# Score rows of 64 queries of two heads with 192 keys, values by halves of queries with a mixed high/low tile, and a new order of the first copies

## The chip, the cores and the metric
One Trainium2 chip, all 8 NeuronCores, each with its own 256 of the 2048 tokens and 128 tokens of halo before them; no core talks to another. The metric is the device time of the slowest core in microseconds. TensorE (PE) multiplies, VectorE (DVE), ScalarE (ACT) and GpSimd (POOL) do the element work, SyncE (SP) issues nearly all transfers.

## The reference, cut to what matters
A decoder layer with two token mixers: a gated short convolution, and sliding-window attention with 16 query heads of 64, 2 key/value heads and a learned sink logit per head; both are projected, gated, added, projected again and added to the input.

```python
h = rmsnorm(x, g_pre)
xc, bg, cg, zc, q, k, v, za, ga, gb = split(h @ w_in)      # 1024 -> 8448 columns
ua = silu(zc) * bg * conv3(cg * xc)
q, k = rope(q), rope(k)
# blocks of 128 queries against 256 keys: the block before and the own one
valid = (kj > qi) & (kj <= qi + 128)
m = max(max(logits), sink); p = exp(logits - m)
att = (p / (sum(p) + exp(sink - m))) @ v
ub = silu(za) * att
merged = sigmoid(ga) * (ua @ w_proj_conv) + sigmoid(gb) * (ub @ w_proj_attn)
out = x + rmsnorm(merged @ w_out, g_post)
```

A query sees exactly 128 of its 256 keys: 64 neighbouring queries together see 192.

## The kernel before, in words
Every matmul is made in float32r with operands split into a high part (rounded) and a low part (the rest): high x high, high x low and low x high. For each weight tile of 128 x 1024 ACT copies the high part (`w_hi`, helper `copy`, L624) and DVE subtracts it for the low part (`w_lo`, helper `minus`, L838). The weights come as 90 such tiles, "units", in 45 pairs; `w_raw` holds 3 pairs, `w_hi` and `w_lo` 5 units. The order of all work is written out by hand: each engine runs a loop over the unit number `now`, with the attention's pieces put at set distances.

TensorE's units are: 0 to 3 and 14 to 17 gate A, 4 and 5 keys and values, 6 to 13 queries, 18 to 49 the convolution (`CONV`, four per tile: two `feature_unit`s with 258 columns, L341, two `wide_unit`s, L355), 50 to 57 the attention gate, then gate B, the two projections and the output projection (`slab_unit`, L364).

Attention runs in 8 steps `u`, each for four heads (`UNIT_HEADS`) and one block of 128 queries. Step u begins at unit 20 + 4u (`scores_after`), and `behind` counts units from there:
- behind 0, PE `scores(u)`: per head two matmuls (high and low keys) of 128 queries by 256 keys into `s_ps`, two banks of PSUM. It waits until P's low part of step u-2 is out of the first of these banks (L470).
- behind 1, DVE `scale_scores`: scale, mask, row maxima (L934).
- behind 2, ACT `exps` with row sums (L688).
- behind 3, DVE `denominators`. POOL `join` (L1165): the previous block's 128 columns are added to the own block's; as each query sees each column in one of the two only, P is then 128 wide.
- behind 4, ACT `normalise` (L697).
- behind 7, PE `transpose_p` (L483), four heads into one bank `pt_flat`.
- behind 8, ACT `probs_hi` copies the high part `pt_hi`, DVE `probs_lo` subtracts for `pt_lo`, POOL `mask_parts` (L1177) multiplies each of the two by the mask of the keys that belong to the previous block.
- behind 9, PE `values(u)` (L500): four matmuls of 512 columns: own values by `pt_lo` and `pt_hi`, and the difference between the previous block's values and the own ones (`v_step`) by the masked low and high parts.
- behind 10, ACT `move_o` and DVE `add_o` (L958, L959) add the halves of the output into `att`.

At the start ACT and DVE alternate between the first input tiles (`input_squares`, `input_hi`, `input_norm`, `input_lo`) and the first weight units; PE's first slab is written out in pieces (`first_slab_high`, `first_slab_low_weights`, `first_slab_low_rows`). SP issues the first weights and inputs, waits for two units' low parts, then issues the next pair and the constants (four transfers, L302 to L306), then weight pairs as buffers come free.

## Time and profile before
| | us |
|---|---|
| median of 3 runs (lowest, highest) | 300.32 (299.57, 300.87) |
| the profiled execution | 299.93 |
| its span, slowest core (core 1) | 298.2 |
| spans of the eight cores | 296.5 to 298.2 |
| PE, DVE, ACT, POOL busy | 286.6, 239.4, 169.1, 48.6 |

The span goes from the first to the last instruction of the core. A busy TensorE is one with a matmul in flight: matmuls overlap in the records, so what one costs in a stream is the distance from one start to the next, not its duration. In the timeline, rows that repeat are merged (x4): first start, time from there to the end of the last, and the count. In brackets stands how long the engine was idle before, and who released it.

### The profile page before, as it was taken

How to read it: one execution, taken by the hardware profiler on the slowest of the kernel's cores; microseconds unless marked ns; L12 is line 12 of the kernel's file. 1: busy time of each engine (PE TensorE's matmuls, PEld its weight loads, DVE VectorE, ACT ScalarE, POOL GpSimd, SP SyncE). 2: the span in 40 equal slices, each digit the busy share in tenths (PEclk: the TensorE clock that was granted, in tenths of full speed). 3: DMA queues.
4: the chain of work that ended last, by engine and by line, in shares of the span. 5: the costliest groups of instructions: out<-in, count | busy, mean ns of one | idle time of the engine just before them, and what ended most of it. 6: DMA issues, size and time to landing. Idle time of an engine off the chain costs nothing.

```text
span 298.2 us, 4360 instructions; the slowest of 8 cores (296.5 to 298.2 us)
## 1 busy us (share of the span) xinstructions
PE 286.6 (96%) x1625; PEld 249.6 (84%) x1625; DVE 239.4 (80%) x392; ACT 169.1 (57%) x294; POOL 48.6 (16%) x46
## 2 busy tenths in 40 slices
PE   4899999999999999999999999999999999999992
PEld 2779988879999999999998988887888888888881
DVE  1587767998899899999999999999996647746625
ACT  2668636546575748476565766855984344443320
POOL 1100040000010525060514243221000000000001
PEclk9799999999999999999999999999999999999997
DMA  6998652473635343344535444444468764453003
GB/s 121 338 311 259 252 171 116 162 258 142 215 134 216 141 143 141 144 157 144 202 129 211 144 147 141 141 144 141 158 259 268 221 221 155 145 207 129 2 0 143
DMA packets 8517, 51.23 MB, mean 172 GB/s; under 512 B 1328, under 2 KB 1456, under 8 KB 2864
## 3 DMA queue, kind: packets, MB, share of 16 engines
q1 hardware_dynamic: 8352, 50.95, 49.4%
q8 instruction: 13, 0.21, 0.3%
q14 instruction: 8, 0.07, 0.1%
q10 hardware_dynamic: 144, 0.00, 0.0%
HBM read 49.90 MB, written 1.05 MB: 171 GB/s over the span
## 4 chain that ended last, share of the span: by engine, by line
PE 52%; DVE 36%; issue 6%; DMA 2%; ACT 1%; POOL 1%; DVEq 0%; POOLq 0%; ACTq 0%
PE ring_ps L364 27%; DVE w_lo L838 13%; PE side_ps L364 7%; PE ring_ps L341 6%; PE ring_ps L355 4%; PE ring_ps L441 3%; DVE prob L934 3%; DMA gpre_cols<-g_pre 2%; DVE conv_y L979 2%; DVE conv_y L975 2%; DVE pt_lo L838 2%; DVE att L835 2%; DVE conv L963 1%; DVE conv L835 1%; DVE zc L963 1%
## 5 line engine op out<-in xcount | busy, mean ns | idle before, releaser
L624 ACT ACTIVATE w_hi<-w_raw 128x1024 fp32r<-128x1024 f32 x90 | 93.7, 1054 | 62.5 <-PE ring_ps L364 34.1
L838 DVE TENSOR_TENSOR w_lo<-w_raw,w_hi 128x1024 fp32r<-128x1024 f32 x90 | 115.9, 1302 | 14.7 <-ACT w_hi L624 14.3
L355 PE MATMUL ring_ps<-h_both,w_hi 128*128 128x512 f32 x192 | 69.7, 400 | 0.0
L364 PE MATMUL ring_ps<-w_hi,h_both 128*128 128x512 f32 x176 | 55.8, 392 | 0.0
L355 PE MATMUL ring_ps<-h_both,w_lo 128*128 128x256 f32 x192 | 49.9, 280 | 0.0
L341 PE MATMUL ring_ps<-h_both,w_hi 128*128 128x258 f32 x256 | 46.1, 282 | 0.0
L355 PEld LDWEIGHTS ring_ps<-h_both,w_hi 128*128 128x128 f32 x192 | 35.8, 188 | 6.7
L341 PEld LDWEIGHTS ring_ps<-h_both,w_hi 128*128 128x128 f32 x256 | 39.4, 188 | 0.3
L364 PEld LDWEIGHTS ring_ps<-w_hi,h_both 128*128 128x128 f32 x176 | 33.0, 188 | 6.8
L355 PEld LDWEIGHTS ring_ps<-h_both,w_lo 128*128 128x128 f32 x192 | 36.3, 189 | 1.4
L341 PE MATMUL ring_ps<-h_both,w_lo 128*128 128x258 f32 x128 | 36.1, 282 | 0.0
L364 PE MATMUL ring_ps<-w_lo,h_both 128*128 128x512 f32 x88 | 34.3, 390 | 0.0
L1165 POOL TENSOR_TENSOR prob<-prob 128x512 f32<-128x512 f32 x8 | 11.7, 1462 | 101.9 <-ACT sinkd L690 101.9
L341 PEld LDWEIGHTS ring_ps<-h_both,w_lo 128*128 128x128 f32 x128 | 24.1, 188 | 0.3
L364 PE MATMUL side_ps<-w_hi,h_both 128*128 128x512 f32 x64 | 20.4, 393 | 0.0
L364 PE MATMUL ring_ps<-w_hi,qu 128*128 128x512 f32 x64 | 20.0, 389 | 0.0
L688 ACT ACTIVATE prob<-prob,negmax 128x256 f32<-128x256 f32 x32 | 15.9, 499 | 6.9 <-DVE negmax L941 6.9
L364 PEld LDWEIGHTS ring_ps<-w_lo,h_both 128*128 128x128 f32 x88 | 16.5, 188 | 3.3
L1177 POOL TENSOR_TENSOR pt_lo<-pt_lo,mask 128x512 fp32r<-128x512 f32 x8 | 18.2, 2278 | 2.6 <-DVE pt_lo L838 2.6
L1183 POOL TENSOR_TENSOR y_left<-y_mean,eps 128x1 f32<-128x1 f32 x2 | 0.4, 189 | 85.0 <-ACT conv L761 85.0
L364 PEld LDWEIGHTS ring_ps<-w_hi,qu 128*128 128x128 f32 x64 | 12.0, 188 | 2.5
L364 PEld LDWEIGHTS side_ps<-w_hi,h_both 128*128 128x128 f32 x64 | 12.0, 188 | 2.5
(133 smaller groups left out, 435.5 us busy)
## 6 DMA issues: line engine op xcount, KB each, us to landing
w_raw<-weights SPq DMA_DIRECT2D x44, 1024.0 KB, 5.1
x_rows<-x SPq DMA_DIRECT2D x2, 512.0 KB, 7.8
w_raw<-weights SPq DMA_DIRECT2D x2, 512.0 KB, 9.4
out<-zc SPq DMA_DIRECT2D x4, 256.0 KB, 2.1
zc<-x SPq DMA_DIRECT2D x1, 512.0 KB, 14.2
prob<-g_post SPq DMA_DIRECT2D x1, 512.0 KB, 7.3
mask<-masks SPq DMA_DIRECT2D x1, 384.0 KB, 7.2
rope<-tables SPq DMA_DIRECT2D x1, 192.0 KB, 6.2
```

Of the source, the lines that this page charges most:

```text
L341: ins = nc.tensor.matmul(dst, w[:, kt, :], moving[:, kt, cols], start=kt == 0 and n == 0, stop=kt == KT - 1 and n == 2)
L355: ins = nc.tensor.matmul(dst, w, moving, start=kt == 0 and n == 0, stop=kt == KT - 1 and n == 1)
L364: ins = nc.tensor.matmul(dst, left[:, kt, cols], w[:, a, :], start=kt == 0 and n == 0, stop=kt == KT - 1 and n == 2)
L441: ins = nc.tensor.matmul(dst, left[:, kt, token_cols(t)], w[:, a, :], start=kt == 0 and m == 0, stop=kt == KT - 1 and m == 2)
L624: return nc.scalar.activation(dst, src, ACT.Copy)
L688: nc.scalar.activation(prob[:, k, head, :], prob[:, k, head, :], ACT.Exp, bias=negmax[:, k, head:head + 1], accum_out=rowsum[:, k, head:he ...
L835: return nc.vector.tensor_tensor(dst, a, b, ALU.mult)
L838: return nc.vector.tensor_tensor(dst, a, b, ALU.subtract)
L934: ins = nc.vector.tensor_tensor_reduce(out=prob[:, k, head, :], in0=s_ps[:, head, :], in1=mask[:, b, :], scale=HD ** -0.5, scalar=sink[:, ...
L963: return nc.vector.tensor_reduce(dst, bank_parts(use), mybir.AxisListType.X, ALU.add)
L1165: nc.gpsimd.tensor_tensor(prob[:, k, :, 0:P], prob[:, k, :, 0:P], prob[:, k, :, P:2 * P], ALU.add)\
L1177: nc.gpsimd.tensor_tensor(part[:, PREV, :, :], f32(part[:, JOINED, :, :]), sees, ALU.mult)\
```

## The change
The 128 queries of a block are taken as two halves of 64. A row of 128 partitions holds 64 queries of two heads, and such a row needs 192 keys only (`SPAN`), so four rows m (two halves by two pairs of heads) replace the four heads.
- `scores`: eight matmuls of 192 columns instead of 256; `qu` is laid out by halves for it (`q_rows`, written by `q_hi` and `q_lo`).
- masks, row maxima, exponentials on 192 columns; the sinks are laid out for the rows (`sink_rows`); the mask comes by four transfers and the key mask by two (`N_CONSTS` 9 instead of 4).
- `join`: two operations of 2 x 64 columns instead of one of 4 x 128.
- `probs_hi`: ACT first makes two copies of 64 partitions x 256 columns into the lower half of a tile `pt_mixed`, then `pt_hi` as before. `probs_lo`: `pt_lo` as before, then two subtractions of 64 x 256 into the upper half of `pt_mixed`; after these it signals `pt_parted`, for which `scores`, `transpose_p` and POOL now wait.
- POOL `mask_mixed`: one operation on `pt_mixed` (512 elements per partition) instead of two on `pt_hi` and `pt_lo`.
- `values`: per half of queries three matmuls of 256 columns (low part and high part by a base of values, `v_base` or `vv`, and the mixed tile by the step, `v_step` of that half) instead of four of 512. `v_base` is made by ACT (`values_base`), `v_step` in eight pieces by ACT and DVE.
- the start: ACT does `input_hi(0, 0)` ahead of `weights_hi(0)` and `input_hi(0, 1)` after `weights_hi(1)`; DVE in the same way; PE takes `first_slab_low_rows(0, 0)` ahead of `first_slab_low_weights(0, 0)`.

```diff
             def scores(u):
...
                 if u > 1:
-                    pe.wait_ge(pt_lo_ready, u - 1)
+                    pe.wait_ge(pt_parted, u - 1)
                 pe.wait_ge(q_ready, TT * (g // 2) + b + 1)
-                for head in range(UNIT_HEADS):
+                for m in range(UNIT_HEADS):
+                    half, pair = divmod(m, 2)
+                    heads, first = UNIT_HEADS * g + 2 * pair, b * P + half * HR
                     for part in (1, 0):
-                        ins = nc.tensor.matmul(s_ps[:, head, :], qu[:, UNIT_HEADS * g + head, token_cols(b)],
-                                               kk[:, g // 2, part, b * P:(b + 2) * P], start=part == 1, stop=part == 0)
+                        ins = nc.tensor.matmul(s_ps[:, m, 0:SPAN],
+                                               q_rows[:, 2 * b + half, heads:heads + 2, :].rearrange("p h n -> p (h n)"),
+                                               kk[:, g // 2, part, first:first + SPAN], start=part == 1, stop=part == 0)
...
             def values(u):
...
-                for n in range(4):
-                    side, pt = (JOINED, PREV)[n // 2], (pt_lo, pt_hi)[n % 2]
-                    v = vv[:, b + 1, g // 2, :] if side == JOINED else v_step[:, b, g // 2, :]
-                    if n == 2:
-                        pe.wait_ge(pt_masked, 2 * u + 2)
-                    ins = nc.tensor.matmul(o_flat, v, pt[:, side, :, :].rearrange("p h n -> p (h n)"),
-                                           start=n == 0, stop=n == 3)
+                for half, v in enumerate((v_base[:, b, g // 2, :], vv[:, b + 1, g // 2, :])):
+                    cols = half_rows(half)
+                    nc.tensor.matmul(o_flat[:, cols], v, pt_lo_flat[:, cols], start=True, stop=False)
+                    nc.tensor.matmul(o_flat[:, cols], v, pt_hi_flat[:, cols], start=False, stop=False)
+                    pe.wait_ge(mixed_ready, u + 1)
+                    ins = nc.tensor.matmul(o_flat[:, cols], v_step[:, half, b, g // 2, :], mixed_flat[:, cols],
+                                           start=False, stop=True)
...
             def probs_hi(u):
                 act.wait_ge(pt_transposed, u + 1)
                 if u > 0:
                     act.wait_ge(o_ready, u)
+                for half in range(2):
+                    copy(mixed_flat[half_keys(0), half_rows(half)], pt_flat[half_keys(half), half_rows(half)])
                 copy(pt_hi_flat, pt_flat).then_inc(pt_hi_ready, 1)
...
             act.dma_start(gpre_cols[:, :], g_pre).then_inc(gpre_loaded, 16)
             input_squares(TILE_ORDER[0])
+            input_hi(0, 0)
             weights_hi(0)
-            for half in range(2):
-                input_hi(0, half)
             input_squares(TILE_ORDER[1])
             weights_hi(1)
+            input_hi(0, 1)
...
             def probs_lo(u):
                 dve.wait_ge(pt_hi_ready, u + 1)
                 minus(pt_lo_flat, pt_flat, f32(pt_hi_flat)).then_inc(pt_lo_ready, 1)
+                for half in range(2):
+                    keys, cols = half_keys(half), half_rows(half)
+                    ins = minus(mixed_flat[half_keys(1), cols], pt_flat[keys, cols], f32(pt_hi_flat[keys, cols]))
+                ins.then_inc(pt_parted, 1)
...
-            def mask_parts(u):
-
-                sees = mask[:, BLOCKS, 0:P].unsqueeze(1).broadcast_to([P, UNIT_HEADS, P])
+            def mask_mixed(u):
+
                 if u == 0:
                     pool.wait_ge(consts_loaded, N_CONSTS)
-                if u > 0:
-                    pool.wait_ge(o_ready, u)
-                for part, ready in ((pt_hi, pt_hi_ready), (pt_lo, pt_lo_ready)):
-                    pool.wait_ge(ready, u + 1)
-                    nc.gpsimd.tensor_tensor(part[:, PREV, :, :], f32(part[:, JOINED, :, :]), sees, ALU.mult)\
-                        .then_inc(pt_masked, 1)
+                pool.wait_ge(pt_parted, u + 1)
+                blocks = pt_mixed[:, :, :, :].rearrange("p a h n -> p (a h) n")
+                nc.gpsimd.tensor_tensor(blocks, f32(blocks),
+                                        in_front[:, :].unsqueeze(1).broadcast_to([P, 2 * UNIT_HEADS, HR]), ALU.mult)\
+                    .then_inc(mixed_ready, 1)
```

## Rows read from the trace of the kernel before

**Rows 1.** The page: busy time of each engine, and the chain by engine.
```profile
PE 286.6 (96%) x1625; PEld 249.6 (84%) x1625; DVE 239.4 (80%) x392; ACT 169.1 (57%) x294; POOL 48.6 (16%) x46
...
PE 52%; DVE 36%; issue 6%; DMA 2%; ACT 1%; POOL 1%; DVEq 0%; POOLq 0%; ACTq 0%
```

**Rows 2.** Windows (length, busy per engine with counts, clock, DMA share, GB/s); one wait.
```profile
20.70:70.50 49.80, 49.62 (x264) 42.41 (x263) 40.42 (x62) 29.26 (x38) 4.45 (x4) 1.00 0.55 194
...
117.10:130.80 13.70, 13.70 (x97) 12.77 (x96) 13.38 (x30) 8.99 (x23) 4.86 (x4) 1.00 0.42 155
...
PEld side_ps L500 <- POOL pt_lo L1177: 0.7, 1, 0.7
```

**Rows 3.** Timeline of one step, TensorE and its weight loads: start, length, what.
```profile
128.62 0.60 PE L483 MATMUL side_ps<-ident,prob 128*128 128x128 f32 x4
131.88 1.12 PE L473 MATMUL side_ps<-kk,qu 128*128 128x256 f32 x8
135.67 0.40 PE L500 MATMUL side_ps<-pt_lo,vv 128*128 128x512 f32 x1
...
136.37 0.39 PE L500 MATMUL side_ps<-pt_hi,v_step 128*128 128x512 f32 x1
...
128.52 0.46 PEld L483 LDWEIGHTS side_ps<-ident,prob 128*128 128x128 f32 x4
```

**Rows 4.** Timeline of the same step, ScalarE.
```profile
129.25 0.60 ACT L624 ACTIVATE pt_hi<-side_ps 128x512 fp32r<-128x512 f32 x1 [0.66 <-PE side_ps L483]
...
137.01 0.77 ACT L624 ACTIVATE otmp<-side_ps 64x256 f32<-64x256 f32 x2
```

**Rows 5.** Timeline of the same step, VectorE.
```profile
127.27 0.41 DVE L958 TENSOR_TENSOR att<-side_ps,otmp 64x256 f32<-64x256 f32 x1
127.69 0.43 DVE L959 TENSOR_TENSOR att<-side_ps,otmp 64x256 f32<-64x256 f32 x1
...
129.93 0.18 DVE L948 RECIPROCAL rden<-denom 128x4 f32<-128x4 f32 x1
130.14 0.69 DVE L838 TENSOR_TENSOR pt_lo<-side_ps,pt_hi 128x512 fp32r<-128x512 f32 x1
130.75 1.64 DVE L838 TENSOR_TENSOR w_lo<-w_raw,w_hi 128x1024 fp32r<-128x1024 f32 x1
...
132.76 0.95 DVE L975 TENSOR_SCALAR conv_y<-conv_u,taps 128x256 f32<-128x256 f32 x1
```

**Rows 6.** Two tiles' instructions: duration ns least/median/most, first and last start.
```profile
L838 DVE TENSOR_TENSOR w_lo<-w_raw,w_hi x90: 1194/1219/2318, 10.7 to 281.3; 128x1024 fp32r<-128x1024 f32 x90
...
L975 DVE TENSOR_SCALAR conv_y<-conv_u,taps x8: 353/954/958, 79.9 to 173.9; 128x256 f32<-128x256 f32 x8
```

**Rows 7.** Timeline, GpSimd: the second mask of that step and of the last.
```profile
131.26 2.30 POOL L1177 TENSOR_TENSOR pt_lo<-pt_lo,mask 128x512 fp32r<-128x512 f32 x1
...
200.47 2.21 POOL L1177 TENSOR_TENSOR pt_lo<-pt_lo,mask 128x512 fp32r<-128x512 f32 x1 [1.96 <-DVE pt_lo L838]
```

**Rows 8.** Timeline of the last step (u = 7), TensorE and VectorE.
```profile
202.07 0.39 PE L500 MATMUL side_ps<-pt_hi,vv 128*128 128x512 f32 x1
202.73 0.50 PE L500 MATMUL side_ps<-pt_lo,v_step 128*128 128x512 f32 x1 [0.27 <-POOL pt_lo L1177]
203.07 0.40 PE L500 MATMUL side_ps<-pt_hi,v_step 128*128 128x512 f32 x1
...
197.36 1.70 DVE L835 TENSOR_TENSOR gates<-gates 128x512 f32<-128x512 f32 x1
...
199.71 0.68 DVE L838 TENSOR_TENSOR pt_lo<-side_ps,pt_hi 128x512 fp32r<-128x512 f32 x1
```

**Rows 9.** Timeline of the start, ScalarE and the DMA issues of SyncE.
```profile
11.49 0.60 ACT L624 ACTIVATE h_both<-side_ps 128x512 fp32r<-128x512 f32 x1 [0.95 <-PE side_ps L398]
...
12.88 1.05 ACT L649 ACTIVATE gates<-x_rows 128x1024 f32<-128x1024 f32 x1
...
18.87 0.62 SPq L306 DMA_DIRECT2D mask<-masks  x1
```

154 lines of the change are left out of this document (103 added, 51 removed).

## The prediction

> **What bounds the kernel now.** I read the page from the top: busy times, then the slices. TensorE is busy 286.6 of 298.2 us [rows 1], outside the start and the last slice all the time, with the granted clock at 1.00, its upper level (2.4 GHz), in both stretches shown [rows 2]. So what TensorE issues, and what it waits for, is the time. Second, the chain of waits: 52% PE but 36% DVE [rows 1]. DVE has no spare time in the attention stretch (13.38 of 13.70 us in one period of four units [rows 2]), yet the longest wait of TensorE's queue on another engine's attention work is one of 0.7 us [rows 2]. A period is one attention step: transposes of P, scores of a later step, values of an earlier one, around four weight units.
>
> Third, the timeline of one period, engine by engine, because the change alters a hand-over in it. Transposes start 128.62 to 128.95 (four, 0.108 apart); ACT copies pt_hi 129.25 to 129.85; DVE makes pt_lo 130.14 to 130.83; the scores of the step after next, which wait for pt_lo (they overwrite its bank), start at 131.88 [rows 3 to 5]. That is 1.0 us of cover. The reader is to see that the scores stand one wide unit behind the transposes, and everything between them and pt_lo must fit in 2.63 us from 129.25.
>
> **Values (L500).** Before, four matmuls of 512 columns per step, (136.37 - 135.67)/3 = 0.233 us apart [rows 3], 0.93 us. After, six of 256 columns. The score matmuls, 256 wide with a weight load each, come (1.12 - 0.28)/7 = 0.120 apart [rows 3]: 0.72 us. Gain 0.21 x 8 steps = 1.7 us, all on TensorE's path (two column halves, so the third and sixth read the mixed tile and wait for its mask).
>
> **Scores (L473).** 64 matmuls go from 256 to 192 columns. No row shows such a width in this format. By slope, (0.233 - 0.120)/256 us a column, 64 columns are 0.028: 0.092 us each, a gain of 1.8 us. The other end is 0, if what paces them is not columns. The transposes stream 128 columns and still come 0.108 apart, as do their weight loads, (0.46 - 0.14)/3 = 0.107 [rows 3]: a floor set by loading 128 weight columns. I take 0.108 from that nearest row: 0.012 x 64 = 0.8 us; 0 and 1.8 are kept for the range.
> The Trainium skill, page "TensorE: Matmul & The Clock Gate", section "LDWEIGHTS (loading the stationary operand)", makes a weight load cost its columns at 1.2 GHz, 107 ns for 128; the trace's 0.107 agrees. The same page's section "Back-to-back issue gap" gives columns at 2.4 GHz plus 2.5 ns, 82.5 ns for 192, and by it the scores would gain 2.4 us; at 256 columns it says 109 ns where the row shows 120, so I don't go by it.
>
> **P's low part and the new wait.** ACT now makes two copies into the mixed tile (64 partitions x 256) before pt_hi, and DVE makes two subtractions of that size after pt_lo; scores, transposes and GpSimd wait for the last (pt_parted). The nearest rows: ACT's pair of 64x256 copies of otmp takes 0.77, so 0.40 from one to the next [rows 4]; DVE's pair L958 and L959 starts 0.42 apart and the second takes 0.43 [rows 5]. Then: ACT 129.25 + 0.40 + 0.40 + 0.60 = pt_hi ready 130.65; DVE, free since 130.11, starts pt_lo 130.68, is through it at 131.38, with the first mixed half at 131.80, the second at 132.23. TensorE loses some 0.17 more at such a release: the last mask ends 202.68, 0.38 after the third value matmul was due (202.30), but that one begins 202.73 and the next 0.34 later instead of 0.23, 0.54 in all [rows 7, 8]. So 132.40. The scores were due at 131.88. So the cover of 1.0 is gone and 0.52 is waited, for u = 2 to 7 (scores(u) waits for step u-2): 6 x 0.52 = 3.1 us. Bounds: if the 64-partition operations overlap by 0.08 as pt_lo and w_lo do (ACT 0.30, DVE 0.34 each) the wait is about 0.06, 0.4 us in all; if they cost 0.05 more each, 0.75, 4.5 us in all.
>
> **GpSimd and its cover.** Two masks per step, the second of 2.30 [rows 7], become one of the same 512 elements; the join goes from 512 elements to two times 128. DVE is blocked by these today: in the period w_lo takes 1.64 once beside the mask and as much once beside the join, where 1.22 is its median, and conv_y 0.95 where 0.35 is its minimum [rows 5, 6]: 0.42 + 0.42 + 0.60, some 1.4 us a period. After, w_lo goes in first behind the mixed halves, the mask ends about 1.15 after w_lo (as today: 133.56 against 132.39 [rows 5, 7]), near 134.5, and values need it near 136.4: hidden. DVE's work in a period: 13.4 - 1.4 + 0.84 (mixed) - 0.3 (narrower maxima, an estimate: 64 of 256 columns of 4 x 0.4 us would be 0.4 at most) = 12.5, with 0.6 of conv_y and 0.2 to 0.4 of joins still blocked, 13.4; the period is 13.70 - 0.31 + 0.52 = 13.9. DVE holds, by half a us. If it didn't, TensorE would wait for that difference each period.
> The last step stalls today, 0.43 + 0.11, for the second mask [rows 8]. There DVE's 1.70 product no longer stands behind a mask (0.69 is what an operation of its size takes in the rows): pt_lo moves from 199.71 to 198.70, mixed halves end 200.24, w_lo 201.38, mask 202.53, restart 202.70; the third matmul is now due at 202.07 - 0.23 + 0.24 = 202.08. Wait 0.62 for 0.54: +0.1 (bounds -0.5 and +1.0).
>
> **Loads and copies at the start.** ACT's input_hi(0, 0) now stands ahead of w_hi(0), which hid in the idle time before it: 11.49, then w_hi 12.00 to 13.06 (1.05), squares from 12.97 instead of 12.88 [rows 9], w_hi(1) as much later; the copy put behind w_hi(1) falls into ACT's wait for the second tile's transposes. The first slab that waits for w_hi(1) is 0.1 late and with it all: +0.1 (bounds -0.3, +0.6: where weights land early, the 0.6 copy no longer covers). DVE's moved subtraction, 0.69, goes ahead of work that TensorE takes up a slab later; DVE has 9.4 of the 49.8 us after the start free [rows 2]. On SP's queue one mask load becomes six issues, near 0.62 each from 18.87 [rows 9]: the last leaves near 22.6, and the next weight pair behind it some 2 us late; TensorE takes it four units on, and the same 9.4 us of DVE cover it and constants that come late: nothing. v_base, four small step parts, sink rows: ACT is busy 8.99 of 13.70 us there [rows 2], DVE adds some 0.7 once: nothing.
>
> **Sum**: -1.7 - 0.8 + 3.1 + 0.1 + 0.1 = +0.8. The profiled execution took 299.93 (span 298.2), to 300.7; the median of the runs is 300.32, 0.4 above it, so 301.1 us.
>
> **Rivals.**
> A, the chain stays covered: the small operations overlap, pt_parted comes before 131.9. For: unequal neighbours on DVE do overlap (pt_lo ends 130.83, w_lo starts 130.75 [rows 5]). Against: both 64-partition pairs in the rows don't. Sum without the 3.1: 298.0.
> B, slower by far: a float32r matmul under 256 columns does not run at one pass. For: nothing in this kernel is below 256 in that format, so nothing shows that it does. Against: 256 and 512 show one pass, (0.233 - 0.120) for 256 columns. A pass of 192 columns is 0.085 by that slope; four would make 0.092 + 3 x 0.085 = 0.347 a matmul: 64 x (0.347 - 0.108) = +15.3, 316.4 us; it decides as soon as a second pass is needed (+4.4).
> The Trainium skill, page "FP8 and Floating Point Precision", lists true FP32 as four passes through the array and reduced-precision FP32 as truncated to FP22; which of the two a narrow float32r takes, the trace does not show.
> C, slower: DVE becomes the bound; its period comes to 14.2 because the mixed parts and GpSimd's joins collide. For: 13.38 of 13.70 now. Against: TensorE never waits for w_lo there. 0.3 x 7 = +2.1: 303.2.
>
> **Numbers.** Forecast 0.53, A 0.20, B 0.17, C 0.10. About 0.5% (1.5 us, 298.8 to 301.8) is what a measurement tells from no change. Of the forecast's 0.53, own range 299.6 to 302.8, 0.03 falls faster, 0.33 same, 0.17 slower. Faster 0.03 + 0.20 = 0.23; same 0.33; slower 0.17 + 0.17 + 0.10 = 0.44. The range 297.6 to 304.3 holds the forecast, A and C with the bounds of the unknown terms (-3.9 to +4.4, cut a little below) and leaves B out.
>
> **What would show it.** TensorE waiting before the first score matmul of steps 2 to 7, half a us each, released by DVE's mixed subtraction; ACT's pt_hi starting 0.8 after the transposes' release; score matmuls 0.108 apart (0.092 or 0.120 shift the sum by 1 us, 0.18 or more is B); value matmuls 0.12 apart; GpSimd's mask near 1.3 plus what w_lo blocks. No wait before the scores makes it A, and wrong by 3 us.

## The result, and the profile after

The changed kernel takes 303.70 us (median of four runs, 302.35 to 304.54), the kernel before 299.94 (four runs of that comparison): a ratio of 1.0118 with a 95% interval from 1.0083 to 1.0152. So it is slower, by 3.8 us. The prediction said 301.1, and slower as the likeliest of the three signs; the time lies in its whole range of 297.6 to 304.3, near the upper end, and 0.9 above the forecast's own range of 299.6 to 302.8.

A median is that of the slowest of eight cores. In the profiled executions the mean of the eight spans is 297.1 us before and 300.1 after, so +3.0; over all four executions of the changed kernel it is 299.9, against 297.2 over those of the kernel before that ran beside the experiments, so +2.8. The rest is the slowest core's distance from the mean, in the profiled executions 1.1 us before and 2.4 after, in the four executions of the changed kernel 0.6 to 2.5. Most of it arises ahead of the first squares: in the changed kernel's profile the cores reach the scores of step 0 at 77.4 to 81.3 us, but 72.2 to 73.6 us after their first squares. The account below explains the 2.8. Five of the experiments (the high parts first, the pair twice at two places, the widths, ScalarE's mixed keys) ran with a granted clock of 0.83 to 0.87 on one die, so of these the other die's steps (cores 0 to 3) are compared and not the times, and of two others (the pair behind the release, the first copies as before) the executions with a lowered clock, two of three and one of four, are left out.

From the page of the changed kernel (slowest core; the line under section 4 is the chain of waits by engine):

```profile
span 302.5 us, 4434 instructions; the slowest of 8 cores (298.7 to 302.5 us)
PE 286.9 (95%) x1641; PEld 249.1 (82%) x1641; DVE 237.8 (79%) x413; ACT 174.5 (58%) x315; POOL 34.4 (11%) x46
PE 74%; DVE 15%; issue 3%; ACT 3%; DMA 2%; POOL 1%; DVEq 0%; POOLq 0%; ACTq 0%
```

Against [rows 1]: TensorE is busy as long as before (286.9 against 286.6 us), in a span that is 4.3 us longer. GpSimd falls from 48.6 to 34.4 us. VectorE, which makes 16 more subtractions, falls from 239.4 to 237.8. What TensorE (PE, and PEld for its weight loads) waits for stands in the list of waits (us in total, times, longest); the last of these four lines is a wait of VectorE.

```profile
PEld side_ps L509 <- issue: 3.7, 6, 0.6
PEld side_ps L538 <- POOL pt_mixed L1245: 1.9, 2, 1.5
PEld side_ps L493 <- issue: 1.0, 1, 1.0
DVE pt_lo L891 <- ACT pt_hi L662: 3.6, 6, 1.5
```

The first line is new: the scores, six times, about 0.6 each. For its releaser the trace names "issue", that is, nothing it can show; what the scores wait for is left to the experiments. The second line was one wait of the last step before and is now two, up to 1.5 us. The third, at the transposes of q, was 0.6 before. The fourth, VectorE's wait for the high parts, was a single one of 0.7 before. In time order one of the waits of the first line looks so (start, duration, engine, line, tiles):

```profile
133.93 0.39 PE L389 MATMUL ring_ps<-h_both,w_hi 128*128 128x512 f32 x1
134.61 0.41 PEld L509 LDWEIGHTS side_ps<-kk,qu 128*128 128x128 f32 x3 [0.60 <-issue]
134.64 0.55 PE L509 MATMUL side_ps<-kk,qu 128*128 128x192 f32 x3 [0.31 <-issue]
```

The last wide matmul starts 133.93 and the scores 134.64, where 0.24 is what such a matmul needs: 0.47 lost here, 0.49 in the mean of the steps. Another 0.08 goes right behind: after the wait the second score matmul starts 0.165 after the first, and without a wait 0.088 (steps 0 and 1, and the kernels below that don't wait). Together a wait costs 0.57. The operations on the mixed tile, by engine (duration min/median/max, first and last start):

```profile
L662 ACT ACTIVATE pt_mixed<-side_ps x16: 357/380/383, 103.6 to 201.0; 64x256 fp32r<-64x256 f32 x16
L891 DVE TENSOR_TENSOR pt_mixed<-side_ps,pt_hi x16: 417/423/429, 105.8 to 204.3; 64x256 fp32r<-64x256 f32 x16
L1245 POOL TENSOR_TENSOR pt_mixed<-pt_mixed,in_front x8: 2272/2338/2350, 106.8 to 204.8; 128x512 fp32r<-128x512 f32 x8
```

Two copies of 0.38 and two subtractions of 0.42 per step now stand between the transposes of P and the release of their bank: 1.60 us, against the cover of 1.0 in [rows 3 to 5].

### The profile page after: what moved, and what is told of

The parts are those of the page before. It is cut to its first block, busy times and chain, and to the rows that moved or that the text cites. A ratio compares the mean times of both kernels' runs of the same rounds, so it can differ in the third digit from the quotient of the medians.

```text
span 302.5 us, 4434 instructions; the slowest of 8 cores (298.7 to 302.5 us)
## 1 busy us (share of the span) xinstructions
PE 286.9 (95%) x1641; PEld 249.1 (82%) x1641; DVE 237.8 (79%) x413; ACT 174.5 (58%) x315; POOL 34.4 (11%) x46
## 4 chain that ended last, share of the span: by engine, by line
PE 74%; DVE 15%; issue 3%; ACT 3%; DMA 2%; POOL 1%; DVEq 0%; POOLq 0%; ACTq 0%
PE ring_ps L398 27%; PE ring_ps L375 15%; PE ring_ps L389 13%; PE side_ps L398 7%; DVE w_lo L891 5%; PE ring_ps L475 3%; PE side_ps L509 2%; DMA gpre_cols<-g_pre 2%; DVE att L888 2%; DVE gates L1029 1%; PE side_ps L520 1%; DVE pt_mixed L891 1%; POOL pt_mixed L1245 1%; DVE qu L891 1%; DVE kk L891 1%
## 5 line engine op out<-in xcount | busy, mean ns | idle before, releaser
L891 DVE TENSOR_TENSOR w_lo<-w_raw,w_hi 128x1024 fp32r<-128x1024 f32 x90 | 110.7, 1243 | 15.7 <-ACT w_hi L662 14.9
L1245 POOL TENSOR_TENSOR pt_mixed<-pt_mixed,in_front 128x512 fp32r<-128x512 f32 x8 | 18.6, 2327 | 37.3 <-DVE pt_mixed L891 37.3
L737 ACT ACTIVATE prob<-prob,negmax 128x192 f32<-128x192 f32 x32 | 14.2, 446 | 10.1 <-DVE negmax L1002 10.1
L1236 POOL TENSOR_TENSOR prob<-prob 128x128 f32<-128x128 f32 x16 | 8.0, 523 | 101.4 <-ACT sinkd L739 101.4
L398 PE MATMUL ring_ps<-w_hi,ua_lo 128*128 128x512 f32 x32 | 12.6, 394 | 0.0
```

The lines of the kernel that those rows point to most:

```text
L398: ins = nc.tensor.matmul(dst, left[:, kt, cols], w[:, a, :], start=kt == 0 and n == 0, stop=kt == KT - 1 and n == 2)
L737: nc.scalar.activation(prob[:, k, m, 0:SPAN], prob[:, k, m, 0:SPAN], ACT.Exp, bias=negmax[:, k, m:m + 1], accum_out=rowsum[:, k, m:m + 1])
L891: return nc.vector.tensor_tensor(dst, a, b, ALU.subtract)
L1236: nc.gpsimd.tensor_tensor(prob[:, k, rows, kept], prob[:, k, rows, kept], prob[:, k, rows, other], ALU.add).then_inc(joined, 1)
L1245: nc.gpsimd.tensor_tensor(blocks, f32(blocks), in_front[:, :].unsqueeze(1).broadcast_to([P, 2 * UNIT_HEADS, HR]), ALU.mult)\
```

## The experiments

In what follows "a step" is the time from the first score matmul of one attention step to that of the next, in the middle of the attention stretch (steps 3 to 6), read from each trace and within 0.05 us the same on every core compared: 13.70 before, 13.96 after. "Theory 1", "rival 2" and so on are those of the expectation that stands above each result. "Mean span" is the mean of the cores' spans of the profiled execution.

**The bank freed at the low parts.**

```diff
-                for half in range(2):                      # ScalarE, probs_hi
-                    copy(mixed_flat[half_keys(0), half_rows(half)], pt_flat[half_keys(half), half_rows(half)])
                 copy(pt_hi_flat, pt_flat).then_inc(pt_hi_ready, 1)
+                act.wait_ge(pt_hi_ready, u + 1)
+                for half in range(2):
+                    ins = copy(mixed_flat[half_keys(0), half_rows(half)],
+                               f32(pt_hi_flat[half_keys(half), half_rows(half)]))
+                ins.then_inc(pt_topped, 1)                 # GpSimd's mask waits for it too
...
                 minus(pt_lo_flat, pt_flat, f32(pt_hi_flat)).then_inc(pt_lo_ready, 1)   # VectorE, probs_lo
+                dve.wait_ge(pt_lo_ready, u + 1)
...
-                    ins = minus(mixed_flat[half_keys(1), cols], pt_flat[keys, cols], f32(pt_hi_flat[keys, cols]))
+                    ins = nc.vector.tensor_copy(mixed_flat[half_keys(1), cols], f32(pt_lo_flat[keys, cols]))
...
-                    pe.wait_ge(pt_parted, u - 1)           # TensorE: scores; the transposes likewise
+                    pe.wait_ge(pt_lo_ready, u - 1)
...
+                pool.wait_ge(pt_topped, u + 1)             # GpSimd: mask_mixed
```

> The changed kernel, but the PSUM bank of the transposed probabilities is freed as soon as their low parts are cut off: ScalarE copies the high parts first and makes its half of the mixed keys out of them afterwards, VectorE makes its half of the mixed keys as copies of the low parts in SBUF, and the scores and the transposes of probabilities wait for the low parts, as in the kernel before. Theory 1 (the chain through the bank: high parts, low parts, two more subtractions, then the scores' weight load): the wait ahead of the scores of steps 2 to 7, 0.54 to 0.60 us each, goes, since the bank is free some 0.85 us (the pair) and 0.6 us (ScalarE's two copies) earlier: -3.4 us, and the mask of the last two steps starts some 0.5 us earlier: 299.5 us (299.0 to 300.3) where the changed kernel takes 303.7. Rival 2 (VectorE's or ScalarE's whole work sets the pace, and the waits only show it): both engines still carry nearly the same work, so 302.8 to 304. Rival 3 (the scores of 64 rows and two heads or their weight loads are themselves slower): the waits go and the time stays over 302.

Measured: 298.04 us (297.62 to 298.76), ratio to the kernel before 0.9927 (0.9906 to 0.9947), mean span 295.8. The list of waits of this kernel has no line for the scores. For the values it has one line, where the changed kernel has two waits:

```profile
PEld side_ps L539 <- POOL pt_mixed L1251: 1.0, 1, 1.0
```

Its two kinds of mixed operations (min/median/max, first and last start):

```profile
L663 ACT ACTIVATE pt_mixed<-pt_hi x16: 416/417/421, 103.1 to 196.4; 64x256 fp32r<-64x256 f32 x16
L1021 DVE CAST pt_mixed<-pt_lo x16: 286/290/293, 103.8 to 198.9; 64x256 fp32r<-64x256 f32 x16
```

A step falls from 13.96 to 13.38 us: 0.58, and six of them are 3.5 of the 4.3 us by which the mean span falls; the last two steps give 1.0 (0.5 expected). The direction and the place are theory 1's; the time came out 1.5 below what it gave (and under its 299.0 to 300.3), 0.5 of it at the last steps and most of the rest the slowest core's distance from the mean, which is 1.2 here and was 2.4. So the waits were for the bank, and rival 3 (slow scores) is out: without the waits the step is 0.32 below the kernel before. Whether the bank's chain or VectorE's load made them, this run can't say, for it relieved both: the copies are 0.13 us shorter each than the subtractions.

**The high parts first.** ScalarE's half alone of that edit: the pair of subtractions and its place stay.

> The changed kernel, but ScalarE copies the high parts first and makes its half of the mixed keys out of them in SBUF afterwards; VectorE's pair of subtractions still reads the bank and still stands ahead of its release. This takes ScalarE's two copies of 0.38 us (0.76 together) out of the chain and nothing else. Theory 1: the waits of 0.54 to 0.60 us ahead of the scores need 0.57 of these 0.76 us, so they go, with 0.2 us of cover left: about -3.4, and -0.7 at the last two steps' mask: 299.6 us (298.8 to 300.3), as near as can be told to the kernel that frees the bank at the low parts, less its 0.5 at the last steps. Rival (only the two subtractions are what the scores wait for, and ScalarE's part is hidden anyway, since VectorE reaches the low parts later than the high parts are ready): the waits stay at 0.5 us, and the time stays over 302.5.

Measured: a step of 13.52 us where 13.38 would be all of it (the six waits shrink to four of at most 0.3):

```profile
PEld side_ps L510 <- issue: 0.9, 4, 0.3
PEld side_ps L539 <- POOL pt_mixed L1250: 1.9, 2, 1.5
DVE pt_lo L895 <- ACT pt_hi L663: 0.6, 1, 0.6
```

So ScalarE's two copies were in the chain, but 0.44 of the 0.58 went and not all, and the last two waits didn't move at all, where theory 1 gave 0.7. VectorE waits for the high parts once, at step 0, and no longer at each step: something other than ScalarE sets its pace. The next runs show what.

**The pair twice, in the chain.**

```diff
                 minus(pt_lo_flat, pt_flat, f32(pt_hi_flat)).then_inc(pt_lo_ready, 1)
+                for half in range(2):
+                    minus(otmp[half_keys(half), :, :].rearrange("p t n -> p (t n)"),
+                          pt_flat[half_keys(half), half_rows(half)], f32(pt_hi_flat[half_keys(half), half_rows(half)]))
```

> The changed kernel with two more subtractions of the same kind as the mixed pair (64x256, one operand from the same PSUM bank, results not used) on VectorE ahead of the pair, between the low parts and the release of the bank. They take 0.42 us each, 0.85 together. Theory 1 (the chain through the bank): each wait of the scores ahead of steps 2 to 7 grows from 0.54-0.60 to about 1.4 us: +5.1, and the masks of the last steps start 0.85 us later each: +0.8 to +1.7; 309.5 us (308.5 to 311) where the changed kernel took 303.7. Rival 2 (VectorE's whole work sets the pace): +0.85 for all of the eight steps, +6.8, or nothing where it is idle; that is too near to theory 1 and is told apart by the next run. Rival 3 (the scores' wait is for something else than the bank): 304 or less.

**The pair twice, elsewhere.** The same work at the end of the addition of a step's outputs.

```diff
                                                by_half(otmp[rows, :, :]))
+                for half in range(2):
+                    extra = otmp[half_keys(half), :, :].rearrange("p t n -> p (t n)")
+                    ins = minus(extra, o_flat[half_keys(half), half_rows(half)], extra)
                 ins.then_inc(o_added, 1)
```

> The changed kernel with the same two extra subtractions (64x256, one operand from PSUM, results not used) on VectorE, but behind the addition of a step's outputs into the attention, outside the chain that frees the bank of the transposed probabilities. Theory 1: VectorE stays some 6 us ahead of PE, so the steps cost nothing more; at most the last two steps' mask comes later where the additions stand ahead of the low parts: 303.5 to 305.0 us. Rival 2 (VectorE's whole work sets the pace): +6.8 us, 310.

Measured: a step of 14.69 with the pair in the chain (+0.73), and 14.43 with the pair elsewhere (+0.47, where theory 1 said nothing). The 0.73 is what the chain grew by: the subtractions that free the bank end 4.37 us after the first transpose starts and ended at 3.63 in the changed kernel, 0.74 more and not 0.85, as the first extra subtraction starts 0.08 before pt_lo's ends. The scores' waits of the two, and VectorE's for the high parts, in that order:

```profile
PEld side_ps L509 <- issue: 8.2, 6, 1.4
DVE pt_lo L891 <- ACT pt_hi L662: 3.6, 6, 1.4
```

```profile
PEld side_ps L509 <- issue: 6.1, 6, 1.2
DVE pt_lo L891 <- ACT pt_hi L662: 1.4, 1, 1.4
```

The second was a miss. My "elsewhere" stands in VectorE's order right ahead of the low parts: zc's sum, a product, the additions, w_lo, the denominators, pt_lo. VectorE waited 0.44 us for the high parts there; the extra work used that up and made them 0.4 late. That can be read as a place in the chain, or as VectorE being full. The next run decides.

**The pair behind the release.**

```diff
                 ins.then_inc(pt_parted, 1)
+                for half in range(2):
+                    ins = minus(conv_y[half_keys(half), :], mask_flat[half_keys(half), 0:T], mask_flat[half_keys(half), T:2 * T])
+                ins.then_inc(extra_done, 1)
+                dve.wait_ge(extra_done, u + 1)
```

> The changed kernel with two extra subtractions of 64x256 (both operands in SBUF, results not used) on VectorE directly behind the pair that releases the bank, and a short wait for their end. The earlier run had its two extra subtractions ahead of the low parts in VectorE's order (behind the addition of the outputs, after the wait for PE's unit): there they were in the chain after all, and cost 0.47 us a step: 0.85 less the 0.44 us for which VectorE waited for the high parts. Theory 1 (what counts is VectorE's work between the wait for PE's unit and the release of the bank): behind the release the same work costs the steps nothing, the six waits of the scores stay at 0.54 to 0.60 us and a step of the steady stretch takes 13.96 us as in the changed kernel; mean span within 0.8 of 300.1 (the masks of the last two steps can move by some tenths, since two operands in SBUF hold GpSimd's mask up). Rival 2 (VectorE's whole work sets the pace): a step takes 14.4 to 14.8 us, mean span 304 or more.

Measured: a step of 15.00 us, mean span 309.1 in one execution. Theory 1 as I had put it is wrong. Rival 2 is right, and gave too little (14.4 to 14.8): the work is behind the release and costs all the same, more than its own 0.85. The timeline of VectorE says why:

```profile
147.79 1.86 DVE L893 TENSOR_TENSOR conv_y<-mask 64x256 f32<-64x256 f32 x2
149.68 1.22 DVE L893 TENSOR_TENSOR w_lo<-w_raw,w_hi 128x1024 fp32r<-128x1024 f32 x1
150.93 0.43 DVE L890 TENSOR_TENSOR conv_u<-ring_ps,conv_c 128x258 f32<-128x258 f32 x1
151.40 0.35 DVE L1047 TENSOR_SCALAR conv_y<-conv_u,taps 128x256 f32<-128x256 f32 x1
```

The two extra subtractions, with both operands in SBUF, took 1.86 us, 0.42 and 1.44: GpSimd's mask is recorded beside them, from 147.83 to 149.35. The conv_y product behind them, 0.82 in the changed kernel at this place, beside the mask's end, then took 0.35. So the step got 1.86 - 0.47 = 1.39 us of work, of which 1.04 shows: VectorE had some 0.4 to spare.

**VectorE's budget.** Now one table settles it. Each fence is the stretch of about three steps of core 0 in one kernel: the columns are the stretch, its length, and busy us (times) of PE, PEld, DVE, ACT and POOL, the granted clock, the DMA share and GB/s. Before, after, the bank freed at the low parts:

```profile
130.70:171.80 41.10, 41.10 (x290) 38.33 (x290) 40.14 (x85) 27.00 (x64) 14.54 (x10) 1.00 0.42 154
```

```profile
132.20:174.00 41.80, 40.75 (x296) 37.89 (x295) 39.29 (x91) 28.27 (x69) 9.56 (x10) 1.00 0.43 152
```

```profile
130.50:170.70 40.20, 40.20 (x297) 38.05 (x296) 38.74 (x91) 28.91 (x70) 9.49 (x9) 1.00 0.43 158
```

The pair in the chain, elsewhere, behind the release; the high parts first:

```profile
135.10:179.20 44.10, 40.85 (x296) 37.97 (x295) 41.58 (x97) 28.26 (x69) 9.66 (x9) 1.00 0.41 145
```

```profile
132.90:176.20 43.30, 40.84 (x296) 38.00 (x296) 41.93 (x97) 28.66 (x70) 9.67 (x10) 1.00 0.42 146
```

```profile
133.80:179.00 45.20, 40.95 (x297) 38.08 (x297) 43.73 (x97) 28.38 (x70) 7.33 (x10) 1.00 0.38 140
```

```profile
130.50:171.20 40.70, 40.70 (x296) 37.99 (x294) 39.41 (x91) 28.85 (x71) 9.49 (x9) 1.00 0.43 156
```

Take length less DVE, over three: VectorE is not busy for 0.84 us a step after, and for 0.84 with the pair in the chain; in both it waits for the high parts at six steps. With the pair elsewhere it is 0.46, behind the release 0.49, with the high parts first 0.43; in these VectorE waits for the high parts once, at step 0, and for no one in the stretch. So 0.43 to 0.49 is what the small gaps between its own 30 to 32 operations take, and VectorE is the bound in these three. To add 0.45 to their busy time again would give back their own length and tests nothing. Two other readings test it:

- With the high parts first, VectorE's work is that of the changed kernel (39.41 against 39.29) and nothing holds it up. From step 2 on the steps take 13.38, 13.45, 13.57, 13.56 and 13.57 us: first TensorE's pace, then, as VectorE falls behind, VectorE's. For the changed kernel's work the busy time and the gaps give 13.10 + 0.45 = 13.55.
- The changed kernel then has 0.84 - 0.45 = 0.39 us a step to spare. The 1.39 behind the release should cost 1.00 and costs 1.04; the 0.85 elsewhere should cost 0.46 and costs 0.47.

So three limits stand close together in the changed kernel: the loop through the bank 13.96, VectorE 13.55, TensorE's own work 13.38 (the step of the kernel with the bank freed; the last experiment tests it). The changed kernel is bound by the loop. With the pair in the chain both grow and the loop stays ahead.

In the kernel before, VectorE has 0.32 us a step in which it isn't busy, with 28 operations, and waits for no one in the stretch either: it had nothing to spare, and 13.70 alone doesn't say which engine set it. That the 0.32 between 13.70 and 13.38 is TensorE's is read from its matmuls, from the start of each to the start of the next: the values take 0.93 us a step before and 0.71 with the bank freed, the scores 0.96 and 0.87, together 0.30.

**The values of the last two steps a unit later.**

```diff
-                    if behind == 9:
+                    if behind == 9 + (u >= STEPS - 2):        # TensorE: values
...
+                attention(unit)                               # TensorE, in the loop over gate B
...
-                    if behind == 10:
+                    if behind == 10 + (u >= STEPS - 2):       # ScalarE: move_o; VectorE: add_o
```

> The changed kernel, but the values of steps 6 and 7, the move of their outputs and the addition into the attention stand one unit of the weight ring later, so that the mask's 2.30 us and VectorE's backlog lie beside one more unit of PE's work. Theory 1: the waits ahead of the last matmuls of the values (0.47 us at step 6 and 1.54 us at step 7) go and nothing takes their place: -2.0 us, 301.7 us (301.2 to 302.3) where the changed kernel takes 303.7; in the profile no wait of the values for the mask is left. Rival: the attention columns of step 7 are then late for the features that follow, or the moved additions delay VectorE's gates, and the wait comes back behind them: 303 to 304.5.

Measured: 301.90 us, ratio 1.0061 (1.0038 to 1.0084), mean span 298.8, a step of 13.96 as in the changed kernel. The mask's waits are gone from the list, and the time is what theory 1 gave, but partly by luck: in their place, in the last stretch of attention, stands

```profile
PEld ring_ps L398 <- DVE gates L1030: 1.3, 1, 1.3
```

and in time order, on TensorE:

```profile
205.69 0.50 PE L398 MATMUL ring_ps<-w_hi,h_both 128*128 128x512 f32 x1 [0.85 <-DVE gates L1030]
```

TensorE waits some 1.0 us for a ring bank that VectorE has not yet summed. From the scores of step 7 to TensorE's first transposes of the merged gates the kernel gains 0.86 us on the changed one instead of 2.0 (the rest of the mean span's 1.35 is an earlier start in this execution; over four executions each it is 1.1). So of the last steps' 2.0 us about half is gone, and half comes back as a wait for VectorE, which is behind with its work there. The rival was half right.

**Both: the bank freed at the low parts, and the late values.**

> The bank freed at the low parts and the values of steps 6 and 7 a unit later, together. Theory: both gains add up, since they are at different places: -3.4 (six waits of the scores) and -2.0 (two waits of the values) from 303.7: 298.3 us (297.7 to 299.0), that is 1.6 us under the kernel before (299.9), which is what the narrower matmuls gave by themselves (values -1.6, scores -0.5, less 0.4 at the transposes of q). Rival (some of the cost is none of these waits, but lost in the matmuls or spread over the engines): 299.5 or more.

Measured: 297.04 us (296.86 to 297.66), ratio 0.9893 (0.9876 to 0.9910), mean span 294.8; 1.3 below the 298.3 expected and under its range. The mean span falls by 5.3 where 5.4 was expected, so here too the difference is mostly the slowest core's distance. TensorE waits for neither the mask nor that ring bank any more; VectorE's work is also 0.2 us a step less (39.29 against 38.74 in three steps). From the scores of step 7 to the first transposes of the merged gates it takes 78.2 us, where the kernel before takes 79.3 and the changed one 80.2. It beats both kernels. The bank freed at the low parts does so by itself (0.9927): the change pays once what it added to the chain is taken out of it. The late values could serve the kernel before as well, whose last step waits 0.54 for the mask [rows 8]; no run tried that.

**The first copies as before.** ScalarE's, VectorE's and TensorE's order at the start is that of the kernel before.

> The changed kernel with the first copies, subtractions and first low-part matmuls in the order of the kernel before. Theory 1 (the split of the first copies is worth nearly nothing, as the stretch from the first squares to the third unit was 14.4, 13.9 and 14.1 us after and 14.1, 14.3 and 14.6 us before): within 0.5 us of the changed kernel, 303.2 to 304.2 us. Rival (the new order of the start has made the slowest core later, and with it a part of the 3.8 us of the medians): 0.7 to 1.5 us faster, about 302.6. Rival 2 (the new start was a gain that the rest has hidden): 304.3 or more.

Measured: 303.76 us (302.92 to 304.79, three executions), ratio 1.0117 (1.0086 to 1.0148), as good as the changed kernel's 1.0118. From the first squares to the scores of step 0 it takes 73.6 us in the mean of the cores, the changed kernel 73.3, the kernel before 73.2; between the cores of one execution this stretch differs by 0.8 to 2.4. Theory 1: the split is worth nothing that can be told, and the medians' 3.8 us don't come from there.

**The widths.**

```diff
                 pe.wait_ge(q_ready, TT * (g // 2) + b + 1)
+                width = (64, 96, 128, 160, 192, 224, 256, 240)[u]
+                for _ in range(24):
+                    nc.tensor.matmul(s_ps[:, 0, 0:width], qu[:, UNIT_HEADS * g, 0:P], kk[:, g // 2, 0, 0:width],
+                                     start=True, stop=True)
```

> The changed kernel with 24 more matmuls of one kind ahead of the scores of each step, all with the same weights of 128 columns, into the bank that the scores then write anew: 64, 96, 128, 160, 192, 224, 256 and 240 columns wide at steps 0 to 7. It measures what a matmul of this kind takes by its width, start to start. Prediction's pricing: 0.093 at 192 columns from the two bounds of its rows (0.080 by width alone, 0.108 taken), 0.120 at 256, and one pass at every width. Theory 1 (time goes by the width with a fixed part, and below some width the weight load of the next matmul is what bounds it): 256 near 0.120, 192 near 0.093 to 0.112, and a floor under which 64 to 128 columns all take the same. Rival (float32r of less than 256 columns goes in more passes): 192 takes 0.2 us or more. The whole takes about 24 x (0.06 to 0.12) more per step, some 19 us in all, on a chain that then covers the waits of the bank, so the time of the whole tells nothing.

Measured on TensorE's timeline (core 0): each group of 24 and what follows it, at widths of 64, 128, 192 and 256.

```profile
78.77 2.76 PE L507 MATMUL side_ps<-kk,qu 128*128 128x64 f32 x24
81.36 0.78 PE L513 MATMUL side_ps<-kk,qu 128*128 128x192 f32 x5
...
109.54 2.87 PE L507 MATMUL side_ps<-kk,qu 128*128 128x128 f32 x24 [0.30 <-issue]
112.24 1.09 PE L513 MATMUL side_ps<-kk,qu 128*128 128x192 f32 x8
...
142.76 2.89 PE L507 MATMUL side_ps<-kk,qu 128*128 128x192 f32 x24 [0.36 <-issue]
145.49 1.06 PE L513 MATMUL side_ps<-kk,qu 128*128 128x192 f32 x8
...
176.05 3.12 PE L507 MATMUL side_ps<-kk,qu 128*128 128x256 f32 x24 [0.35 <-issue]
179.00 1.04 PE L513 MATMUL side_ps<-kk,qu 128*128 128x192 f32 x8
```

Start to start that is 2.59, 2.70, 2.73 and 2.95 us for 24: 0.108, 0.113, 0.114 and 0.123 each. The median distance within a group is 0.111 to 0.113 at each of the seven widths from 64 to 240, and 0.120 at 256. So 192 columns take no second pass (rival B of the prediction is out), and there is a floor of 0.112 that doesn't go with the columns. That it is the weight load ahead of each matmul is the likeliest reading, but no run varied the weights. (The expectation gives 0.080 as the prediction's price by width alone; the prediction has 0.092.) The Trainium skill, page "TensorE: Matmul & The Clock Gate", section "LDWEIGHTS (loading the stationary operand)", has 128 weight columns take 107 ns, and the floor is 5 ns above that. The Trainium skill's same page, section "Back-to-back issue gap", has a sustained stream of loads and matmuls of 128 columns at some 81 ns each, and this stream takes 112. The formula that the prediction sets aside stands there for a single matmul by itself, not for such a stream.

**The scores wide again,** on the version with both edits: each score matmul computes 256 columns, of which 192 are read.

```diff
-                    nc.tensor.matmul(s_ps[:, m, 0:SPAN], ..., kk[:, g // 2, part, first:first + SPAN], ...)
+                    nc.tensor.matmul(s_ps[:, m, :], ..., kk[:, g // 2, part, b * P:(b + 2) * P], ...)
```

> The version with the bank freed at the low parts and the late values (mean span of its cores 294.84 us, 13.38 us a step in the steady stretch), but every score matmul computes 256 columns again, of which 192 are read. This undoes the narrower scores alone. By the prediction's term (0.120 against 0.108 us, eight matmuls a step): +0.1 us a step, +0.8 in all. Its other bound, by width alone (0.080): +0.3 a step, +2.6. The steady step went from 13.70 to 13.38 where no wait is left; the values account for 0.20 of these 0.32 (0.93 to 0.72 predicted), so +0.10 to +0.12 a step is expected: mean span 295.7 (295.4 to 296.1). Rival (the narrower scores give nothing, the weight load bounds both): no difference.

Measured, in one execution: a step of 13.44 against 13.38, +0.06, as eight matmuls at 0.120 instead of 0.112 give, where 0.10 to 0.12 was expected; mean span 295.0, +0.1, which is within what two executions differ by and under the 295.4 to 296.1 expected. So the narrower scores give about half of what was expected. Of the 0.32 us by which the step falls below the kernel before without the waits, this leaves 0.26 for the values, which by their starts give 0.22, and whatever else TensorE lost.

**The sinks' copies later,** on the version with both edits. In every kernel with the changed code VectorE stands idle before the second rotation of q; in the kernel before it doesn't (there one starts 0.80 after the last, here 1.21). The changed kernel, VectorE and then TensorE at the transposes of q that wait for it:

```profile
53.84 0.69 DVE L952 TENSOR_TENSOR att<-att 128x512 f32<-128x512 f32 x1
55.05 1.35 DVE L888 TENSOR_TENSOR att<-ring_ps,rope 128x512 f32<-128x512 f32 x3 [0.52 <-DVE att L952]
69.08 0.63 PE L493 MATMUL side_ps<-ident,conv 128*128 128x128 f32 x4 [0.59 <-DVE qu L891]
```

```diff
-            for rows in range(2):                                # ahead of unit Q
-                ins = nc.vector.tensor_copy(sink_rows[half_keys(rows), :], sink[half_keys(rows), rows:HEADS:2])
-            ins.then_inc(sinks_ready, 1)
...
+                if now == CONV + 2:                              # the same three lines, behind steps_lo(0)
```

> The version with the bank freed at the low parts and the late values, but the two small copies that stack the sinks' columns on VectorE stand behind the base of unit 20 instead of ahead of unit 6: the instructions of VectorE up to there are two fewer. It asks where VectorE's idle 0.46 us ahead of the second rotation comes from, which every kernel with the changed code shows at the same instruction (and the kernel before does not), and with it the 0.41 us by which PE waits longer at the transposes of q. Theory 1 (it hangs on where the instruction stands in VectorE's stream, as when its next instructions are fetched): the gap moves to another instruction or goes, and 0 to 0.4 us are gained: mean span 294.4 to 294.9. Rival (it waits for something that the changed order of PE or ScalarE makes late): the gap stays at the same instruction with 0.46 us, and the time is that of the version, 297.0.

The same places of this kernel:

```profile
51.05 0.69 DVE L957 TENSOR_TENSOR att<-att 128x512 f32<-128x512 f32 x1
51.85 1.02 DVE L893 TENSOR_TENSOR att<-ring_ps,rope 128x512 f32<-128x512 f32 x2
65.87 0.52 PE L494 MATMUL side_ps<-ident,conv 128*128 128x128 f32 x3 [0.19 <-DVE qu L896]
```

The gap (0.52 in these rows, not the 0.46 of the expectation) is gone, on all cores and without another in its place (0.80 from start to start), and TensorE's wait falls from 0.59 to 0.19; in the kernel before it was 0.18. Mean span 294.4 (-0.45; over all executions 294.2 against 294.6); the median, 297.33 with a ratio of 0.9893 (0.9852 to 0.9933), can't tell it from the version's 297.04. The run changed nothing that the rotation reads, only how many instructions stand ahead of it, so the idle time seems to hang on the instruction's place in VectorE's stream. What happens there no view names, and it stays open.

**ScalarE makes all of the mixed keys,** on that last version, to see what bounds it.

```diff
+                act.wait_ge(pt_lo_ready, u + 1)                  # ScalarE, behind its own half
+                for half in range(2):
+                    ins = copy(mixed_flat[half_keys(1), half_rows(half)], f32(pt_lo_flat[half_keys(half), half_rows(half)]))
                 ins.then_inc(pt_topped, 1)
...
-                    ins = nc.vector.tensor_copy(mixed_flat[half_keys(1), cols], f32(pt_lo_flat[keys, cols]))   # VectorE
```

> The last version (bank freed at the low parts, late values, sinks' copies later), but ScalarE makes the other half of the mixed keys too, as copies of the low parts in SBUF once they are there: VectorE loses its two copies of 0.29 us a step, ScalarE, busy for 9.6 us of a step of 13.4, gains two of 0.42 us. It asks what bounds the steady step of that version, 13.38 us, where PE waits for nothing and VectorE is busy for 12.91 us of it. The runs with extra work on VectorE had 0.43 to 0.49 us a step in which it wasn't busy although nothing held it, so VectorE alone needs 12.91 + 0.45 = 13.36 us. Theory 1 (PE bounds it): the step stays at 13.38 us, mean span 294.4 as before, time 297.0 (296.4 to 297.6). Theory 2 (VectorE bounds it, and PE's matmuls fill up unseen): the step falls towards 13.36 - 0.58 = 12.8 us, at least to 13.2; mean span 293.3 or less. Rival (ScalarE's wait for the low parts holds up the normalisation behind it and with it the transposes): 13.5 us or more.

Measured: a step of 13.39 us, unchanged, and no wait of TensorE in the stretch (its time and mean span, which were expected too, can't be told). The stretch, and VectorE's wait for the high parts:

```profile
130.60:171.00 40.40, 40.40 (x297) 38.25 (x296) 37.14 (x85) 31.57 (x76) 6.54 (x9) 1.00 0.43 160
DVE pt_lo L899 <- ACT pt_hi L663: 4.2, 6, 0.8
```

VectorE is busy for 12.38 us a step here instead of 12.91, waits at each step, and nothing follows. Theory 1: TensorE bounds the new version, and what is left is to be had from its matmuls alone.

## Why the prediction was right or wrong

The time lies in the range, and the mechanism named for it, the bank released too late, is the one the experiments show. One term failed all the same, the last steps' mask, and one cost was missing; the range held the result only through what it took in for rival C and for the unknown terms.

- **The scores' new wait** (+3.1, 6 x 0.52): right in place, cause and count. Measured 6 x 0.57 = 3.4 by the matmuls' starts, 3.5 by the steps. From ScalarE's first copy to the end of the last subtraction it had 2.98 us, and 2.99 was measured (3.63 - 0.64 behind the first transpose); the wait's other 0.05 is spread over the hand-overs from and to TensorE. Rival A is out: neither pair overlaps (0.77 and 0.86 for two).
- **The values** (-1.7) and **the scores** (-0.8): together -0.31 a step, measured 13.70 - 13.38 = 0.32. By the matmuls' starts the values give 0.22 a step, 1.7 in all, and the scores 0.09, 0.7 in all; by the run that undoes the narrower scores alone these give 0.06, 0.5 in all, as the floor is 0.112 and not the 0.108 of the transposes. The bound of 1.8 by columns alone was far off, and the choice of the nearest row was the right one.
- **VectorE holds, by half a us** (rival C at 0.10): right. The loop's 13.96 stands 0.4 above VectorE's 13.55; it is busy for 13.10 us a step, where the prediction added up 13.4. C's time, 303.2, is nearer to the measured 303.7 than the forecast's 301.1, but not for C's reason. The argument that TensorE never waits for w_lo was weak, though. VectorE keeps some us ahead of TensorE with w_lo while its other work, in the same order, is full: it had 0.4 us a step to spare, and what was added beyond that showed in the step, behind the release as well as ahead of it.
- **The last steps' mask** (+0.1, bounds -0.5 and +1.0): this step failed. TensorE's waits for it were 0.54 at step 7 before [rows 8] and are 0.47 at step 6 and 1.54 at step 7 after, +1.5, outside its bounds. The rows of the last step:

```profile
203.16 0.68 DVE L891 TENSOR_TENSOR pt_lo<-side_ps,pt_hi 128x512 fp32r<-128x512 f32 x1
203.87 0.86 DVE L891 TENSOR_TENSOR pt_mixed<-side_ps,pt_hi 64x256 fp32r<-64x256 f32 x2
204.81 2.30 POOL L1245 TENSOR_TENSOR pt_mixed<-pt_mixed,in_front 128x512 fp32r<-128x512 f32 x1 [11.59 <-DVE pt_mixed L891]
205.60 0.28 PE L536 MATMUL side_ps<-pt_hi,v_base 128*128 128x256 f32 x1
207.16 0.39 PE L538 MATMUL side_ps<-pt_mixed,v_step 128*128 128x256 f32 x1 [1.28 <-POOL pt_mixed L1245]
```

  The prediction took the last step by itself: one pair of subtractions, less the 1.0 us that an unblocked product gives back. By it the mask would end 0.45 after the third matmul is due (202.53 against 202.08); here it ends 1.39 after (204.81 + 2.30 = 207.11 against 205.60 + 0.12). Its pt_lo starts 3.38 us ahead of that due time in the prediction and 2.56 here. The 0.82 between is about step 6's pair, 0.86, by which VectorE is behind as well (it has no idle stretch between step 6's low parts and the end of step 7's mixed parts), and step 6 itself, which waited for nothing before, was not looked at.
- **The start** (+0.1) and the constants (0): can't be told. From the first squares to the scores of step 0 it is 73.3 against 73.2 us, of which the next item takes 0.4, and the stretch differs by up to 1.4 between the cores; the old order gains nothing.
- **Missing altogether**: the idle 0.52 us of VectorE before the second rotation, and with it 0.4 us at the transposes of q. Nothing in the trace of before could have told it.

The sum in those terms: TensorE's work -2.4 by the matmuls' starts, the scores' waits +3.4, the last steps +1.5, the transposes of q +0.4: +2.9, where the prediction had +0.8. The traces' stretches agree: from a matmul of the first weight units, 15 us behind the first squares, to the scores of step 0 +0.4 (57.9 and 58.3 us), from there to the scores of step 7 +1.6, from there to the end +0.7, together +2.8, as the mean span over all executions. Of the error of 2.1 in this sum 1.4 is the last steps, 0.4 the q transposes and 0.3 the waits; the medians' other 1.0 is the slowest core's distance, on which the prediction had no term. That the median still fell inside the range is in part luck.

## What to carry to other kernels

When a change adds small operations between the last reader of a PSUM bank and its release, add them up against the cover, and then ask whether they need to be there: here copies out of what is in SBUF already did the same, and turned a ratio of 1.0118 into 0.9927 (0.9893 with the last values a unit later as well). An engine that prepares weights some us ahead may still be full; the length of a stretch less the busy time, against the few tenths that small gaps take, shows what it has to spare. The few tenths are read from a kernel in which the engine waits for no one, and tested on another. Where work falls behind over several steps, work the last one out with the step before it, not alone.

## What the runs showed of the hardware

- A float32r matmul with a weight load of 128 columns ahead of each takes 0.112 us start to start at seven widths from 64 to 240 columns, and 0.120 at 256.
- Of two subtractions of 64x256 with both operands in SBUF (1.86 us together), with GpSimd's mask started beside the first, the first took 0.42 and the second 1.44, and the mask 1.52; beside a subtraction of 128x1024 that started ahead of it the mask took 2.34, and that subtraction 1.23. The conv_y product took 0.82 beside the mask's end and 0.35 after it.
- After a wait of half a us, the second of a row of TensorE's matmuls of 192 columns starts 0.165 after the first, where it is 0.088 without a wait: the wait costs more than the first matmul's delay shows.
- A copy of 64x256 out of SBUF took VectorE 0.29 us, and the subtraction with a PSUM operand 0.42; ScalarE's copy took 0.42 out of SBUF and 0.38 out of PSUM.
- Two instructions more or fewer ahead of it made 0.52 us of idle time on VectorE come and go at an unrelated instruction.
